# Sample group's products in four column groups of TensorE, with some of its small operations on GpSimd

### What does this kernel compute?

```python
h = rmsnorm(x, norm_g)
proj = h @ w_in                      # 1024 -> 2560: a_in | a_gate | u | v | b_gate, 512 each
d = trailing_mean(past + a_in, windows 2/4/8/16) - a_in
a_out = (d @ w_pool per group) * scale * silu(a_gate)
vn = rmsnorm per head (v)
b_out = u * (tril(w_s) @ vn + b_s) * silu(b_gate)     # sample: one row, so vn * w_s[0, 0] + b_s[0]
y = x + concat(a_out, b_out) @ w_out
# outputs: final rmsnorm of y (prompt, sample), last 15 rows of a_in, last vn rows
```

### What was edited?

The products of the sample group with `win` and `wout`, and those that give the last 15 pooling rows, go through a new function. It issues, for each of 8 steps of the contraction, four products with the same 16 columns of weights, to PSUM partitions 0, 32, 64 and 96 of one bank. The four projections v, a_gate, a_in and b_gate are one such call with 512 columns each; u is cut into four times 128 columns and the output into four times 256. The first two calls use a transposes' bank. Several small sample operations move from VectorE to GpSimd, where each waits for the operation before it, and places in the order change. The pooling rows are stored with four transfers in place of one.

```diff
@@ Sched.emit
+        if eng == POOL and dma is None:
+            prev = [o for o in self.ops[POOL][-40:] if o.dma is None][-1:]
+            if part:
+                deps = list(deps) + prev
+            elif self.part is not None:
+                deps = list(deps) + [self.part]
+            self.part = op if part else None
@@
-        def proj_s(l, col0):
-            pf, pfb = bankF.alloc()
-            proj(l, col0, pf[0:NS, :], pfb, lambda k: hTs[:, k, :], lambda k: win[l][:, col0 // 512, k, :],
-                 [buf("hTs")])
+        def colmm(l, lhsT, jobs, reads, tbank=False):
+
+            if tbank:
+                pt, pfb = bankT.alloc()
+                pf = pt[:, :].bitcast(F32)
+            else:
+                pf, pfb = bankF.alloc()
+
+            def f(h):
+                r = None
+                for k in range(8):
+                    for q, rhs in enumerate(jobs):
+                        w = rhs(k)
+                        r = h.matmul(out=pf[Q[q], 0:w.shape[-1]], lhsT=lhsT(k), rhs=w, start=(k == 0), stop=(k == 7))
+                return r
+            S.emit(PE, f, reads=reads, writes=[pfb])
             return pf, pfb
@@
+        S_BLOCKS = (C_V, C_AGATE, C_AIN, C_BGATE)
+
+        def s_proj(l):
+            smp_st[l, "p"] = colmm(l, lambda k: hTs[:, k, :],
+                                   [lambda k, c=c: win[l][:, c // 512, k, :] for c in S_BLOCKS],
+                                   [buf("hTs")] + [b for c in S_BLOCKS for b in wbufs(l, c)], tbank=True)
+
         def s_a(l):
...
+                for g, w in enumerate(WINDOWS):
+                    s = slice(g * 128, (g + 1) * 128)
+                    S.emit(POOL, lambda h, s=s, w=w, out=out, in_=in_, f_w=f_w: h.tensor_scalar(
+                        out=out[:, s], in0=in_[:, s], scalar1=f_w(w), scalar2=None, op0=ALU.mult), reads=rd, writes=wr, part=True)
+            S.emit(POOL, lambda h: h.tensor_tensor(out=ds_s, in0=sv, in1=tmp_s, op=ALU.add),
+                   reads=[buf(f"ssum{l}"), buf("tmp_s")], writes=[buf("ds_s")], part=True)
@@ s_v
-            S.emit(DVE, f_s, reads=[buf("vns"), buf("ws00"), buf("bs0")], writes=[buf("s_s")])
+            S.emit(POOL, f_s, reads=[buf("vns"), buf("ws00"), buf("bs0")], writes=[buf("s_s")], part=True)
@@
         def s_u(l):
...
+            smp_st[l, "u"] = colmm(l, lambda k: hTs[:, k, :],
+                            [lambda k, q=q: win[l][:, C_U // 512, k, 128 * q:128 * q + 128] for q in range(4)],
+                            [buf("hTs")] + wbufs(l, C_U), tbank=True)
+
+        def s_u2(l):
...
+                for q in range(4):
+                    s = slice(128 * q, 128 * q + 128)
+                    r = h.tensor_tensor(out=sgb_s[:, s], in0=pu[Q[q], 0:128], in1=sgb_s[:, s], op=ALU.mult)
+                return r
+            S.emit(DVE, f_u, reads=[pub, buf("sgb_s")], writes=[buf("sgb_s")])
+            S.emit(POOL, lambda h: h.tensor_tensor(out=mixs[:, WA:D], in0=sgb_s, in1=s_s, op=ALU.mult),
+                   reads=[buf("sgb_s"), buf("s_s")], writes=[buf("mixs")], part=True)
@@ s_pool
-            S.emit(DVE, lambda h: h.tensor_tensor(out=mixs[:, 0:WA], in0=psc_bc, in1=sga_s, op=ALU.mult),
-                   reads=[buf("psc_bc"), buf("sga_s")], writes=[buf("mixs")])
+            S.emit(POOL, lambda h: h.tensor_tensor(out=mixs[:, 0:WA], in0=psc_bc, in1=sga_s, op=ALU.mult),
+                   reads=[buf("psc_bc"), buf("sga_s")], writes=[buf("mixs")], part=True)
@@ s_out
+            pf, pfb = colmm(l, lambda k: mixTs[:, k, :],
+                            [lambda k, q=q: wout[l][:, q // 2, k, 256 * (q % 2):256 * (q % 2) + 256] for q in range(4)],
+                            [buf("mixTs"), buf(f"wout{l}_0"), buf(f"wout{l}_1")])
...
+                for q in range(4):
+                    s = slice(256 * q, 256 * q + 256)
+                    r = h.tensor_tensor(out=xs_sb[:, s], in0=pf[Q[q], 0:256], in1=xs_sb[:, s], op=ALU.add)
@@ hooks_of, items 2 and 4
-                hk["ag"] = [lambda: s_a(l), lambda: s_v(l), lambda: s_gate(l, 0)]
-                hk["bg"] = [lambda: s_gate(l, 1), lambda: s_u(l)]
+                hk["ag"] = [lambda: s_proj(l), lambda: s_a(l), lambda: s_gate(l, 0), lambda: s_gate(l, 1)]
+                hk["bg"] = [lambda: s_u(l), lambda: s_v(l)]
+                hk["h1"] = [lambda: s_v2(l)]
+                hk["h2"] = [lambda: s_u2(l), s_tr_ds]
@@ run_item, the last group of each layer
-                pf, pfb = proj_tm(l, TPG - 1, C_AIN)
-                S.emit(ACT, lambda h, pf=pf: h.copy(out=vnf[96:128, :], in_=pf[96:128, :]), reads=[pfb],
-                       writes=[buf("vnf")])
-                S.emit(SP, lambda h: h.dma_start(out=pp_d[l], in_=vnf[128 - PB:128, :]), reads=[buf("vnf")], dma=_okey())
+                pf, pfb = colmm(l, lambda k: hT[:, k, GT - NS:GT],
+                                [lambda k, q=q: win[l][:, C_AIN // 512, k, 128 * q:128 * q + 128] for q in range(4)],
+                                [buf(f"hT{TPG - 1}")] + wbufs(l, C_AIN))
+                S.emit(ACT, lambda h, pf=pf: h.copy(out=vnf[:, 0:128], in_=pf[:, 0:128]), reads=[pfb], writes=[buf("vnf")])
+                for q in range(4):
+                    S.emit(SP, lambda h, q=q: h.dma_start(out=pp_d[l][:, 128 * q:128 * q + 128],
+                                                          in_=vnf[32 * q + NS - PB:32 * q + NS, 0:128]),
+                           reads=[buf("vnf")], dma=_okey())
```

More of the change, by code:

```diff
@@ L71, in __init__, with emit @@
         self.all = []
-    def emit(self, eng, fn, reads=(), writes=(), deps=(), dma=None, group=False):
+        self.part = None
+    def emit(self, eng, fn, reads=(), writes=(), deps=(), dma=None, group=False, part=False):
         op = Op(eng, fn, dma, group)
+        if eng == POOL and dma is None:
[5 more added lines that the diff above has]
+            self.part = op if part else None
         reads = _flat(reads)
@@ L680, in s_tr @@
             transpose_s(hbs, buf("hbs"), 1, 8, hTs[:, :, :], buf("hTs"), l)
+        S_BLOCKS = (C_V, C_AGATE, C_AIN, C_BGATE)
[3 more added lines that the diff above has]
+                                   [buf("hTs")] + [b for c in S_BLOCKS for b in wbufs(l, c)], tbank=True)
         def s_a(l):
-            pa, pab = proj_s(l, C_AIN)
-            S.emit(ACT, lambda h: h.copy(out=ains, in_=pa[0:NS, :]), reads=[pab], writes=[buf("ains")])
+            pa, pab = smp_st[l, "p"]
+            S.emit(ACT, lambda h: h.copy(out=ains, in_=pa[Q[2], :]), reads=[pab], writes=[buf("ains")])
@@ L685, in s_a @@
             S.emit(SP, lambda h: h.dma_start(out=pso_d[l][:, PB - 1, :], in_=ains), reads=[buf("ains")], dma=_okey())
[L686 to L698, removed]
-        def s_v(l):
-            pv, pvb = proj_s(l, C_V)
-            c, rb = v_stats(l, pv, pvb, sq_s, buf("sq_s"), NS)
-            v_scale(l, pv, pvb, c, rb, vns, buf("vns"), NS)
+            sv = ssum[:, l * 512:(l + 1) * 512]
@@ new lines, in s_a @@
+            ssb = [buf(f"ssum_{c}") for c in range(8)]
+            for out, in_, f_w, rd, wr in ((sv, sv, lambda w: 1.0 / w, ssb, [buf(f"ssum{l}")]),
+                                          (tmp_s, ains, lambda w: 1.0 / w - 1.0, [buf("ains")], [buf("tmp_s")])):
+                for g, w in enumerate(WINDOWS):
+                    s = slice(g * 128, (g + 1) * 128)
+                    S.emit(POOL, lambda h, s=s, w=w, out=out, in_=in_, f_w=f_w: h.tensor_scalar(
+                        out=out[:, s], in0=in_[:, s], scalar1=f_w(w), scalar2=None, op0=ALU.mult), reads=rd, writes=wr, part=True)
@@ L704, in s_v, with s_v2 @@
+            S.emit(POOL, lambda h: h.tensor_tensor(out=ds_s, in0=sv, in1=tmp_s, op=ALU.add),
+                   reads=[buf(f"ssum{l}"), buf("tmp_s")], writes=[buf("ds_s")], part=True)
+        def s_v(l):
+            pv, pvb = smp_st[l, "p"]
+            smp_st[l, "v"] = v_stats(l, pv, pvb, sq_s, buf("sq_s"), NS)
+        def s_v2(l):
+            pv, pvb = smp_st[l, "p"]
+            v_scale(l, pv, pvb, *smp_st[l, "v"], vns, buf("vns"), NS)
             S.emit(SP, lambda h: h.dma_start(out=cvs_d[l], in_=vns), reads=[buf("vns")], dma=_okey())
@@ L712, in f_s, with f_u, s_tr_ds @@
                 return r
-            S.emit(DVE, f_s, reads=[buf("vns"), buf("ws00"), buf("bs0")], writes=[buf("s_s")])
+            S.emit(POOL, f_s, reads=[buf("vns"), buf("ws00"), buf("bs0")], writes=[buf("s_s")], part=True)
         def s_gate(l, ab):
             dst, db = ((sga_s, buf("sga_s")), (sgb_s, buf("sgb_s")))[ab]
-            pg, pgb = proj_s(l, (C_AGATE, C_BGATE)[ab])
-            S.emit(ACT, lambda h: h.activation(out=dst, in_=pg[0:NS, :], func=AF.Silu), reads=[pgb], writes=[db])
+            pg, pgb = smp_st[l, "p"]
+            S.emit(ACT, lambda h: h.activation(out=dst, in_=pg[Q[(1, 3)[ab]], :], func=AF.Silu), reads=[pgb], writes=[db])
         def s_u(l):
[L721 to L725, removed]
+            smp_st[l, "u"] = colmm(l, lambda k: hTs[:, k, :],
```

(19 more changed lines are left out.)

### What does the profiler show before the change?

The page is one execution under the profiler, slowest core; times in us unless marked ns, Lnnn a source line. Parts: engine busy times, 40 slices in busy tenths (PEclk is TensorE's granted clock), DMA queues, the critical chain, the costliest instruction groups (busy, mean ns, idle before and its releaser), DMA issues.

```text
span 477.4 us, 7515 instructions; the slowest of 8 cores (473.7 to 477.4 us)
## 1 busy us (share of the span) xinstructions
PE 449.9 (94%) x2236; PEld 203.4 (43%) x2236; DVE 310.0 (65%) x665; ACT 178.2 (37%) x296; POOL 120.4 (25%) x211
## 2 busy tenths in 40 slices
PE   2779999999999999999999999999999999999991
PEld 1334444444444444444444434444444444444440
DVE  1655747659857576866586866667556655876665
ACT  3425342481026503248232740035501570333154
POOL 8345012510072102341038100053102410271000
PEclk9989999999999999999999999999999999999997
DMA  7999999943158223620446005100040003320013
GB/s 196 177 174 181 210 268 183 173 77 65 26 100 152 58 43 91 202 111 1 88 159 194 5 3 63 27 2 27 5 89 1 0 2 66 112 97 18 0 45 132
DMA packets 35651, 43.26 MB, mean 91 GB/s; under 512 B 27166, under 2 KB 27678, under 8 KB 34044
## 3 DMA queue, kind: packets, MB, share of 16 engines
q0 software_dynamic: 4288, 20.45, 22.3%
q1 hardware_dynamic: 5116, 14.88, 9.9%
q10 hardware_dynamic: 26208, 7.45, 8.3%
HBM read 42.19 MB, written 10.09 MB: 109 GB/s over the span
## 4 chain that ended last, share of the span: by engine, by line
PE 71%; DVE 10%; issue 6%; ACT 5%; POOL 3%; DMA 2%; ACTq 1%; DVEq 0%; POOLq 0%
PE pF L534 48%; PE pF L1023 17%; DMA xg<-x 2%; PE pF L996 2%; PE pF L754 1%; PE pF L959 1%; DVE ss L611 1%; ACT vscr L792 1%; DVE xg L1029 1%; POOL ss L443 1%; ACTq L513 1%; DVE hT L523 1%; DVE Tt L585 1%; DVE vn_sb L623 1%; ACT vscr L479 1%
## 5 line engine op out<-in xcount | busy, mean ns | idle before, releaser
L534 PE MATMUL pF<-hT,win 128*128 128x512 bf16 x1024 | 232.5, 381 | 2.5 <-DVE vn_sb L623 2.5
L534 PEld LDWEIGHTS pF<-hT,win 128*128 128x128 bf16 x1024 | 99.2, 98 | 119.0 <-issue 6.2
L1023 PE MATMUL pF<-wout,mix 128*128 128x512 bf16 x512 | 114.2, 379 | 1.4 <-DVE mix L978 0.8
L1023 PEld LDWEIGHTS pF<-wout,mix 128*128 128x128 bf16 x512 | 48.9, 98 | 62.0 <-issue 5.4
L1029 DVE TENSOR_TENSOR xg<-pF,xg 128x512 f32<-128x512 f32 x64 | 44.0, 688 | 31.2 <-PE pF L1023 30.0
L534 PE MATMUL pF<-win,hT 128*128 128x512 bf16 x272 | 61.4, 381 | 1.6 <-DVE hT L505 1.0
L491 ACT ACTIVATE hb<-xg,ssx 128x1024 bf16<-128x1024 f32 x28 | 31.9, 1142 | 74.0 <-PE pF L1023 56.8
L479 ACT ACTIVATE vscr<-xg 128x1024 bf16<-128x1024 f32 x40 | 42.2, 1056 | 36.4 <-DVE xg L1029 27.9
L608 ACT ACTIVATE vscr<-pF 128x512 f32<-128x512 f32 x32 | 19.1, 597 | 79.0 <-PE pF L534 64.0
L442 POOL TENSOR_SCALAR ssx<-ssx 128x1 f32<-128x1 f32 (+3 forms) x24 | 7.6, 317 | 160.9 <-ACT vscr L479 160.6
L442 POOL TENSOR_SCALAR ss<-ss 128x4 f32<-128x4 f32 (+1 forms) x34 | 10.4, 306 | 133.1 <-DVE ss L611 132.7
(11 more groups left out here) (108 smaller groups left out, 347.3 us busy)
## 6 DMA issues: line engine op xcount, KB each, us to landing
win<-win_h POOLq DMA_DIRECT2D x8, 1024.0 KB, 41.7
y<-xg SPq DMA_DIRECT2D x12, 512.0 KB, 3.5
xg<-x SPq DMA_DIRECT2D x9, 512.0 KB, 5.2
wout<-wout_h POOLq DMA_DIRECT2D x4, 1024.0 KB, 32.4
xg<-x POOLq DMA_DIRECT2D x7, 512.0 KB, 45.9
win<-win_h POOLq DMA_DIRECT2D x4, 256.0 KB, 13.1
win<-win_h POOLq DMA_DIRECT2D x2, 512.0 KB, 19.7
y<-hT SPq DMA_DIRECT2D x4, 256.0 KB, 2.1
```

Source lines behind the costliest of these rows:

```text
L534: r = h.matmul(out=out_ap, lhsT=lhsT(k), rhs=rhs(k), start=(k == 0), stop=(k == 7))
L1023: r = h.matmul(out=pf[:, :], lhsT=mix[:, k, i * 128:(i + 1) * 128], rhs=wout[l][:, hf, k, :], start=(k == 0), stop=(k == 7))
```

### How long did it take before?

| what | value |
|---|---|
| median of 3 runs | 479.31 us (478.38 to 479.91) |
| the profiled execution | 479.06 us, span of its slowest core 477.4 us |
| spans of the eight cores | 473.7 to 477.4 us |
| granted TensorE clock, mean by core | 0.990 to 0.994 |
| TensorE busy (products) | 449.9 us, 94% |
| VectorE, ScalarE, GpSimd busy | 310.0 us (65%), 178.2 us (37%), 120.4 us (25%) |
| chain that ended last, by engine | TensorE 71%, VectorE 10%, issue 6%, ScalarE 5%, GpSimd 3%, DMA 2% |

### Did it help?

Faster: a run takes 3.4% less time than it did.

The kernel after takes 462.99 us (median of 4 runs, 462.76 to 463.38) against 479.4 us before (4 runs, 478.38 to 479.91). The ratio is 0.9661, with a 95% interval of 0.9644 to 0.9678: 16.4 us, or 3.4%, faster. 466 us with 461.5 to 472 was predicted.

The account below looks back on a forecast made before the run. TensorE was taken as the limit in both sample stages. Products falling from 12.6 to 6 us a layer save 13 us over two layers; 0.5 us a layer given back cancels the banks' gain: 466 us, range 461.5 to 472.

Parts of the forecast that it names:

- a sample layer's products: TensorE's 56 sample products of 512 columns per layer: 12.6 us before, 4.6 to 8.7 us after, taken as 6.
- four products in row groups that ran together: Four bias products took 0.39 us together, not four times 0.22; if column groups do the same, projections take 1.8 us.
- the short products' rate of issue: For u and output, 32 short products each: issue rate counts, 1.4 us, or 2.9 us with weight loads one behind another.
- The last pooling rows: About 1.8 us a layer on TensorE, said to gain next to nothing because their 32 products are bound by issue too.
- The wait for the projections' bank: The projections' own banks were said to end a TensorE wait of about 0.5 us a layer.
- The give-back: 0.5 us a layer allowed for hand-overs before the transposes and u and output sums as four instructions; cancels the banks' gain.
- GpSimd's hand-over: A product after VectorE's scaling of pooled rows moves to GpSimd, with a hand-over each, just before transposes TensorE waits for.
- 4.6 us a layer: Lower end of the predicted time for a layer's sample products on TensorE, 4.6 to 8.7 us, with 6 taken.

### Why was the prediction nearly right, and where its terms were off?

- **Main cause: four column groups of TensorE stream at once.** The prediction put a sample layer's products at 6 us in place of 12.6 us, by likeness to four products in row groups that ran together. The direction and the mechanism were right. Measured, they went from 12.38 to 3.37 us a layer. With the column groups taken out, and with them only the shared banks and the four stores of the pooling rows, the kernel took 479.7 us, against 478.8 us of the kernel before on the same chip and 463.0 us of the kernel after: without the column groups nothing of the gain is left.
- **The mis-sized step: the short products' rate of issue.** The prediction read the pace of many short products from eight tiny transposes in 0.35 us (32 in 1.4 us), with 2.9 us if weight loads ran one behind the other. 32 products of 128 columns took 0.55 us, and 32 of 256 columns 0.98 us. About half of the 0.35 us was the time that one product takes from start to end (0.16 us); single transposes of that row begin 0.025 us apart. And the four products of a step in column groups begin 3 to 4 ns apart, so the pace of single products was not the limit; their 89 ns loads overlap. That mis-sized the layer by 2.6 us. The Trainium skill's "TensorEngine Tiling (Array Packing)" (Key Properties) says that different tiles can load weights and multiply in parallel; the trace agrees, with 128 loads of 89 ns in 2.3 us of busy time.
- **The last pooling rows were said to gain next to nothing**, by the same step. They went from 1.73 to 0.55 us each, 2.4 us in two layers.
- **The wait for the projections' bank was said to end**, and it did: 0.44 and 0.66 us are gone. They are gone as well in the kernel without column groups, where v keeps its new bank and its new place.
- **The give-back was put on GpSimd's hand-over, 0.5 us a layer.** The hand-over delayed nothing: GpSimd ended 0.6 us before TensorE began the transposes. The give-back is larger, 4.9 us of new waits, and 3.8 us of them lie in VectorE's queue (1.1 us stands under Open): TensorE spends less time on products beside which VectorE's work had fitted. With the same products issued one group after the other, so that u's took 1.24 in place of 0.55 us, the waits of 0.35 and 0.66 us behind them were gone. But not all of it comes from the shorter products. In the kernel without column groups 0.58, 0.23 and twice 0.17 us of such waits were left (and 0.51 us for ScalarE); they come from the rest of the change, its new places and moved operations, and from which was not isolated. Exchanging two operations in VectorE's queue moved one wait of 0.91 us to the next place, where 0.17 us became 1.00 us, and left the time at 463.1 us. Moving 1.70 us of additions behind the last output sums removed a wait of 1.00 us in the next item, and with it 1.1 us on every core between the first sample product and the end.
- **GpSimd's part is worth something only with the column groups.** With them, and the small operations back on VectorE, the kernel took 469.2 us; without them the moved operations bring nothing (479.7 us). The prediction counted the move as a cost only; it guards 6.2 us of the gain.
- **The sum, and the luck in it.** 20.4 us of products went, 4.3 us came back as waits, and 16.0 us of span were won. The prediction had 13 us and nothing net of waits: the products were underrated by 7 us, the waits by 4 us, and the two errors partly cancelled. The products alone would have given 479.4 - 20.4 = 459.0 us, below the range. The smallest time that the prediction's own terms give, 4.6 us a layer, is 479.3 - 2 x 8.0 = 463.3 us; that 463.0 us lies in the range hangs on the 1.8 us that the range goes lower, for which no reason was given.
- **Open:** the wait of 1.11 us at the start of item 4 (layer 1, the item with its sample stage), for the scaling of transposed rows. ScalarE's queue took 5.02 us for three transposing transfers there, against 3.98 us before; its next operations then come later, and VectorE waits 1.92 us for them in place of 0.88 us before it can scale the rows. What made the transfers longer was not isolated. The rows are those of ScalarE's timeline, kernel before and kernel after:

```profile
230.36 3.98 ACTq L513 DMA_TRANSPOSE hT<-hb  x3
```

```profile
223.27 5.02 ACTq L522 DMA_TRANSPOSE hT<-hb  x3
```

### What carries over to other kernels?

Products with few columns of weights, which stand in TensorE's queue as whole products, are worth packing side by side in column groups, and the groups are to be interleaved in the program: here 32 products then took little more than the time of eight (1.84 us against 1.73 us). Before this, look at who used those products as cover: the engine that worked beside them (here VectorE) can become the next limit, and its work has to leave with them, or part of the gain comes back as waits. Here reordering that engine's queue mostly moved such a wait (463.1 us against 463.0 us), and putting work back into the queue lengthened it (469.2 us).

### What did the runs show of the hardware?

- **A step of four products in column groups takes as long as one product of that width.** Among the single products of the kernel after, the four of a step begin 3 to 4 ns apart, and the next step begins 0.216, 0.109 or 0.056 us after it with 512, 256 or 128 columns. Full products of 512 and 128 columns begin 0.216 and 0.056 us apart too. That is 0.42 ns a column, and 2 to 3 ns a step. The calls took 1.84, 0.98 and 0.55 us, 0.1 us more than eight such steps each. The sample products of before, without column groups, also took 0.1 us more than their number times 0.216 us (5.28 us for 24, 3.55 us for 16), so this is not a price of the column groups.
- **The groups overlap even when they are issued in turn.** With eight products of one group issued ahead of the next group's, the four projections took 4.44 us, where 7.01 us are measured without column groups and 1.84 us interleaved. One group alone takes about 1.73 us, and each next group began 0.87 us after the one ahead of it, so two ran side by side.
- **A wait can cost more than itself.** After TensorE had stood for 2.75 us, in layer 0 of the run with the small operations on VectorE, its granted clock went from 1.00 to 0.50 (2.4 to 1.2 GHz) on all eight cores, and on the slowest one 16 products took 5.25 in place of 3.89 us. After a wait of 2.68 us in layer 1 of the same run it fell on cores 6 and 7 alone, where the next 16 took 5.57 and 4.70 us; on the other six they took 3.88 or 3.89 us.
